# Feed-forward up and gate products with weights as the stationary operand: channels on partitions, no transposes, no copies

**Profiler page.** How to read it: one execution, slowest core, us unless ns; L and a number is a source line. 1 busy time by engine, 2 the same in 40 slices (tenths; PEclk the granted TensorE clock), 3 DMA queues, 4 the chain that set the end, 5 groups by cost and what they waited for, 6 DMA issues and landing times.

```text
span 2366.4 us, 29939 instructions
## 1 busy us (share of the span) xinstructions
PE 2307.8 (98%) x11168; PEld 1911.9 (81%) x11168; DVE 1681.8 (71%) x1865; ACT 985.8 (42%) x1001; POOL 133.8 (6%) x193
## 2 busy tenths in 40 slices
PE   8899999999999999999999999999999999999997
PEld 7788888788878888788888778787888888888886
DVE  6688887877867877778783567885556666666666
ACT  4543443433434334433333356444444434444442
POOL 2011010000000000000001001000000000000000
PEclk9999999999999999999998999999999999999999
DMA  8777776677777778777636545454555555555553
GB/s 288 245 257 249 255 259 213 214 283 263 271 248 282 249 265 284 243 256 276 236 111 189 152 134 164 136 181 143 188 185 191 182 194 182 190 182 190 183 189 107
DMA packets 262123, 503.45 MB, mean 213 GB/s; under 512 B 16801, under 2 KB 70353, under 8 KB 261168
## 3 DMA queue, kind: packets, MB, share of 16 engines
q1 hardware_dynamic: 230656, 382.39, 48.6%
q0 software_dynamic: 31120, 119.14, 14.7%
q10 hardware_dynamic: 288, 1.11, 0.1%
HBM read 498.90 MB, written 3.69 MB: 212 GB/s over the span
## 4 chain that ended last, share of the span: by engine, by line
PE 54%; issue 36%; DVE 4%; DMA 3%; ACT 2%; POOL 0%; SPq 0%; ACTq 0%; DVEq 0%; POOLq 0%
PE pair_t L400 16%; PE pair_t L402 15%; PE pair_t L401 15%; DMA raw<-in_attn_w_in_dram 1%; PE turn L508 1%; PE sc L745 1%; DVE w_lo L394 1%; ACT w_hi L389 1%; DVE m_acc L993 1%; PE sc L737 1%; PE sc L1519 1%; DMA m_raw<-in_w_mod_dram 0%; PE sc L598 0%; PE sc L616 0%; PE turn L1528 0%
## 5 line engine op out<-in xcount | busy, mean ns | idle before, releaser
L394 DVE TENSOR_TENSOR w_lo<-raw,w_hi 128x2048 fp32r<-128x2048 f32 (+1 forms) x371 | 824.4, 2225 | 544.2 <-ACT w_hi L389 539.6
L389 ACT ACTIVATE w_hi<-raw 128x2048 fp32r<-128x2048 f32 (+1 forms) x371 | 691.1, 1864 | 1109.5 <-DMA raw<-in_ret_w_in_dram 365.1
L400 PE MATMUL pair_t<-w_hi,x_hi 128*128 128x512 f32 (+2 forms) x2112 | 825.8, 391 | 11.2 <-DVE w_lo L394 8.3
L402 PE MATMUL pair_t<-w_hi,x_lo 128*128 128x512 f32 (+2 forms) x2112 | 811.7, 384 | 0.0
L401 PE MATMUL pair_t<-w_lo,x_hi 128*128 128x512 f32 (+2 forms) x2112 | 811.3, 384 | 0.0
L400 PEld LDWEIGHTS pair_t<-w_hi,x_hi 128*128 128x128 f32 x2112 | 402.3, 190 | 94.7 <-DVE w_lo L394 11.4
L402 PEld LDWEIGHTS pair_t<-w_hi,x_lo 128*128 128x128 f32 x2112 | 401.8, 190 | 78.7
L401 PEld LDWEIGHTS pair_t<-w_lo,x_hi 128*128 128x128 f32 x2112 | 402.6, 191 | 73.9
L993 DVE SCALAR_TENSOR_TENSOR m_acc<-m_raw,csilu,m_acc 128x1024 f32<-128x1024 f32 x180 | 230.8, 1282 | 5.4 <-DMA m_raw<-in_w_mod_dram 2.0
L400 PE MATMUL pair_t<-w_hi,f_hh 128*128 128x512 f32 x352 | 138.2, 393 | 0.7 <-DVE f_hl L2252 0.7
L402 PE MATMUL pair_t<-w_hi,f_hl 128*128 128x512 f32 x352 | 138.2, 393 | 0.0
(11 more groups left out here) (340 smaller groups left out, 2119.5 us busy)
## 6 DMA issues: line engine op xcount, KB each, us to landing
m_raw<-in_w_mod_dram POOLq DMA_DIRECT2D x96, 1024.0 KB, 6.5
raw<-in_ret_w_in_dram SPq DMA_DIRECT2D x192, 512.0 KB, 4.7
raw<-in_w_up_dram SPq DMA_DIRECT2D x176, 512.0 KB, 4.2
raw<-in_w_down_dram SPq DMA_DIRECT2D x88, 512.0 KB, 4.5
raw<-in_attn_w_in_dram SPq DMA_DIRECT2D x64, 512.0 KB, 4.7
raw<-in_ret_w_out_dram SPq DMA_DIRECT2D x64, 512.0 KB, 4.8
raw<-in_w_in_dram SPq DMA_DIRECT2D x56, 512.0 KB, 4.6
raw<-in_attn_w_out_dram SPq DMA_DIRECT2D x32, 512.0 KB, 5.6
```

The costliest lines, as they stand in the source:

```text
L389: act.activation(chunk(w_hi, c, width), chunk(raw, c, width), ACT.Copy).then_inc(sem("hi"), 1)
L394: v.tensor_tensor(chunk(w_lo, c, width), chunk(raw, c, width), chunk(w_hi, c, width).bitcast(F32), ALU.subtract).then_inc(sem("lo"), 1)
L400: pe.matmul(to, xh, wh, start=start, stop=False)
L402: return pe.matmul(to, xl, wh, start=False, stop=stop)
```

**Old kernel.**

| | us |
|---|---|
| median of 3 runs | 2376.2 |
| lowest and highest | 2370.7 and 2379.89 |
| the profiled execution | 2368.33 |
| its span in the trace | 2366.4 |
| feed-forward layer in the trace, about 1600 to 2366 | 766 |
| busy: PE, PEld, DVE, ACT | 98%, 81%, 71%, 42% |

**Computes.**

```python
def conv_ffn(h, w_up, conv_w, conv_b, w_down):        # D_FF = 5632, conv of width 3 along the tokens
    u, g = jnp.split(h @ w_up, 2, axis=-1)
    u = lax.conv_general_dilated(u, conv_w[:, None, :], window_strides=(1,),
        padding=((CONV_WIDTH - 1, 0),), ..., feature_group_count=D_FF) + conv_b
    return (jax.nn.silu(u) * g) @ w_down
```

**Patch.** Up and gate products swap their operands: 128 x 128 of the weights are stationary, and 256 tokens of the activations move. A block is then 16 x 4 x 3 = 192 matmuls of 256 columns, and the result has channels on partitions, four tiles of 128 channels x 256 tokens in two banks. That is the layout that the taps and the gate multiplication read, so the transposes, the copies to `f_u` and `f_g` and these two tiles go away. The up product stays in `pair[0]`, where ACT and DVE read it for the convolution; the gate product goes to `turn`, where DVE reads it; the chunks of the down product alternate between `pair[1]` and `sc`, and each of them waits for the sum two chunks back. The fills are 20 in place of 28.

```diff
@@ -253,7 +253,6 @@
         at["byte"] = arena
-        f_u, f_g = take("f_u", [NT, CB]), take("f_g", [NT, CB])
         f_c, f_h = take("f_c", [4, T]), take("f_h", [4, T])
         f_par = take("f_par", [4, 4])
         f_hh, f_hl = take("f_hh", [4, T], F32R), take("f_hl", [4, T], F32R)
@@ -277,6 +276,7 @@
         pair = [[bank("pair0_t0"), bank("pair0_t1")], [bank("pair1_t0"), bank("pair1_t1")]]
         turn = [bank("turn0"), bank("turn1")]
         sc = [bank("sc0"), bank("sc1")]
+        f_out = [pair[1], sc]
         S = {}
@@ -425,7 +425,7 @@
                 if after:
                     after(c)
-        def output(pe, b, oh, ol, order, before, after=None, slot=None, half=None):
+        def output(pe, b, oh, ol, order, before, after=None, slot=None, half=None, banks=pair):
             for c in range(CH):
                 before(c)
@@ -434,7 +434,7 @@
                     if half and t == 1:
                         half(c)
                     for k in range(CH):
-                        mm = product(pe, pair[order[c]][t][:, :], oh[:, k, t * P:(t + 1) * P],
+                        mm = product(pe, banks[order[c]][t][:, :], oh[:, k, t * P:(t + 1) * P],
                                      ol[:, k, t * P:(t + 1) * P], c, k, CB, k == 0, k == CH - 1)
                         if k == CH - 1 and t == 1:
                             mm.then_inc(sem("products"), 1)
@@ -1715,12 +1715,25 @@
             def before(c):
                 if c == 0:
                     pe.wait_ge(sem("f_hl"), f)
-                    pe.wait_ge(sem("f_u"), f if last else f + 1)
-                if c == 1:
-                    pe.wait_ge(sem("f_g"), f if last else f + 1)
-                if c >= 2:
-                    pe.wait_ge(sem("f_scaled"), 2 + 4 * (f - 1) + c - 1)
-            output(pe, f_block(f, 0) if last else f_block(f, 2), f_hh, f_hl, [0, 1, 0, 1], before, after)
+                pe.wait_ge(sem("f_scaled"), 2 + 4 * (f - 1) + c - 1)
+            output(pe, f_block(f, 0) if last else f_block(f, 2), f_hh, f_hl, [0, 1, 0, 1], before, after, banks=f_out)
+
+        def project_turned(pe, b, banks, before):
+
+            for c in range(CH):
+                before(c)
+                pe.wait_ge(sem("lo"), CH * b + c + 1)
+                for k in range(CH):
+                    kk = CH * c + k
+                    for m in range(4):
+                        to = banks[m // 2][:, m % 2 * T:(m % 2 + 1) * T]
+                        wh, wl = w_hi[:, c, k, m * P:(m + 1) * P], w_lo[:, c, k, m * P:(m + 1) * P]
+                        pe.matmul(to, wh, x_hi[:, kk, :], start=kk == 0 and m % 2 == 0, stop=False,
+                                  skip_group_check=True)
+                        pe.matmul(to, wh, x_lo[:, kk, :], start=False, stop=False, skip_group_check=True)
+                        mm = pe.matmul(to, wl, x_hi[:, kk, :], start=False, stop=kk == KC - 1,
+                                       skip_group_check=True)
+                mm.then_inc(sem("products"), 1)
         def pe_feed_forward(pe, f):
             first = isinstance(f, int) and f == 0
@@ -1729,34 +1742,15 @@
                 if first:
                     pe.wait_ge(sem("turn_lo"), 24 + 2 * (c + 1))
                 elif c == 0:
-                    pe.wait_ge(sem("f_u"), f)
-                    pe.wait_ge(sem("f_scaled"), 2 + 4 * (f - 1) - 1)
-            project(pe, f_block(f, 0), pair[0], before=u_before)
+                    pe.wait_ge(sem("f_conv"), f)
+            project_turned(pe, f_block(f, 0), pair[0], u_before)
             def g_before(c):
                 if c == 0 and not first:
-                    pe.wait_ge(sem("f_g"), f)
-                    pe.wait_ge(sem("f_scaled"), 2 + 4 * (f - 1))
-
-            def turn_u(c):
-                if c == 0:
-                    pe.wait_ge(sem("f_u"), f + 1)
-                    if not first:
-                        pe.wait_ge(sem("f_conv"), f)
-                    pe_turn_pairs(pe, f_u, "f_u_turned")
-            project(pe, f_block(f, 1), pair[1], before=g_before, after=turn_u)
-
-            def turn_g(c):
-                if c == 0:
-                    pe.wait_ge(sem("f_g"), f + 1)
-                    if not first:
-                        pe.wait_ge(sem("f_h"), f)
-                    for b in range(2):
-                        pe_transposes(pe, sc[b], f_g, [2 * b, 2 * b + 1]).then_inc(sem("f_g_turned"), 1)
-            if first:
-                turn_g(0)
-            else:
-                pe_f_output(pe, f, turn_g)
+                    pe.wait_ge(sem("f_h"), f)
+            project_turned(pe, f_block(f, 1), turn, g_before)
+            if not first:
+                pe_f_output(pe, f)
         def pe_second_block(pe):
             pe_second_attention(pe)
@@ -1767,7 +1761,7 @@
             with pe.Fori(1, FG) as f:
                 pe_feed_forward(pe, f)
             pe.wait_ge(sem("f_conv"), FG)
-            pe_fill(pe, turn[0], 28)
+            pe_fill(pe, pair[0][0], 20)
             pe_f_output(pe, FG)
@@ -1936,28 +1930,14 @@
                 act_f_hi(act, f)
             H(2)
             act.wait_ge(sem("products"), CH * B[0] + 4)
-            if not first:
-                act.wait_ge(sem("f_u_turned"), 2 * f)
-            for t in range(NT):
-                ins = act.activation(f_u[:, t, :], pair[0][t][:, :], ACT.Copy)
-            ins.then_inc(sem("f_u"), 1)
-            H(2)
             act.wait_ge(sem("f_par"), f + 1)
             if not first:
                 act.wait_ge(sem("f_h"), f)
             for k in range(4):
-                if k % 2 == 0:
-                    act.wait_ge(sem("f_u_turned"), 2 * f + k // 2 + 1)
-                ins = act.activation(f_c[:, k, :], turn[k // 2][:, k % 2 * T:(k % 2 + 1) * T], ACT.Identity,
+                ins = act.activation(f_c[:, k, :], pair[0][k // 2][:, k % 2 * T:(k % 2 + 1) * T], ACT.Identity,
                                      bias=f_par[:, k, 3:4], scale=f_par[:, k, 2:3])
             ins.then_inc(sem("f_tap"), 1)
             H(2)
-            act.wait_ge(sem("products"), CH * B[1] + 4)
-            if not first:
-                act.wait_ge(sem("f_g_turned"), 2 * f)
-            for t in range(NT):
-                ins = act.activation(f_g[:, t, :], pair[1][t][:, :], ACT.Copy)
-            ins.then_inc(sem("f_g"), 1)
             act.wait_ge(sem("f_conv"), f + 1)
             act.activation(f_c[:, :, :], f_c[:, :, :], ACT.Silu).then_inc(sem("f_silu"), 1)
             H(len(ahead))
@@ -2253,7 +2233,7 @@
                     .then_inc(sem("f_hl"), 1)
             def sum_rows(b, c):
-                vec_scaled_sum(v, "f_scaled", 2 + 4 * (f - 1) + c, CH * b + c + 1, c, pair[c % 2], f_y, 1,
+                vec_scaled_sum(v, "f_scaled", 2 + 4 * (f - 1) + c, CH * b + c + 1, c, f_out[c % 2], f_y, 1,
                                NT + CH + c + 1 if last else 0)
             if last:
                 low()
@@ -2286,7 +2266,7 @@
             v.wait_ge(sem("f_tap"), f + 1)
             for tap in (1, 2):
                 for k in range(4):
-                    src = turn[k // 2][:, k % 2 * T:(k % 2 + 1) * T - tap]
+                    src = pair[0][k // 2][:, k % 2 * T:(k % 2 + 1) * T - tap]
                     ins = v.scalar_tensor_tensor(out=f_c[:, k, tap:], in0=src, scalar=f_par[:, k, 2 - tap:3 - tap],
                                                  in1=f_c[:, k, tap:], op0=ALU.mult, op1=ALU.add)
                     if tap == 1:
@@ -2302,9 +2282,9 @@
             if not first:
                 v.wait_ge(sem("f_hh"), f)
                 v.wait_ge(sem("f_hl"), f)
+            v.wait_ge(sem("products"), CH * B[1] + 4)
             for b in range(2):
-                v.wait_ge(sem("f_g_turned"), 2 * f + b + 1)
-                ins = v.tensor_tensor(f_h[:, 2 * b:2 * b + 2, :], gview(sc[b][:, :], 2),
+                ins = v.tensor_tensor(f_h[:, 2 * b:2 * b + 2, :], gview(turn[b][:, :], 2),
                                       f_c[:, 2 * b:2 * b + 2, :], ALU.mult)
             ins.then_inc(sem("f_h"), 1)
             if not first:
```

**Forecast.** PE's unbroken row of matmul starts was taken to bound the kernel. The terms -3.9 (group 0), +8.4 (groups 1 to 9), +1.6 (group 10) and +1.6 (tail) sum to +7.7 us, on 2376.2 giving 2384 us; range 2366 to 2402.

**Outcome.** The edit hardly moved the run time (+0.46%).

| | before | after |
|---|---|---|
| median | 2371.39 us (18 runs) | 2382.59 us (18 runs) |
| lowest to highest | 2364.95 to 2379.89 | 2376.08 to 2388.25 |
| ratio | | 1.0046, 95% interval 1.0036 to 1.0057 |
| span of the profiled execution | 2366.4 | 2381.7 |
| first up matmul to the end of the span | 766.0 | 777.4 |

The changed kernel is slower by 0.46%, some 11 us; the forecast was +7.7 us. The last row is the better witness. The kernels of this study run the same code up to the feed-forward layer (but for e12, the last of them), and yet they reached it anywhere between 1600.4 and 1609.9 us (e12 at 1598.0). The layer's own length agrees to a few tenths between kernels that should be alike, but for what the clock does behind an idle PE (experiments 2 and 6).

What follows compares the result with a forecast made beforehand.

Steps and rivals of the forecast that it cites:

- What bounds the kernel: Feed-forward loop: PE never waits, so distance and number of matmul starts make the path; an iteration is 67.31 us.
- Turned products, +1.22 us a block: Up and gate blocks: 192 matmuls 0.1198 us apart, 23.00 us against 21.78; +2.44 us an iteration.
- Transposes, 0.88 us each eight: Feed-forward loop: the 16 transposes a group go from PE's path, saving 1.76 us.
- Copies worth nothing, but for group 0: ACT: 44 copies of 0.585 us go, gaining nothing except in group 0, where PE waits for one.
- group 0 -3.9 us: Boundary of groups 0 and 1: 5.48 us of wait, transposes and slow clock go; -5.48 - 0.88 + 2.44 us.
- The new wait, 0.25 us: Down chunk 2 waits for DVE's first sum: 0.25 us in each of groups 1 to 9, bounds 0 and 0.5.
- Group 10 hangs on the gate product: Last down block waits for f_hl, whose chain follows the gate product; group 10 costs 2.44 - 0.88 = +1.6 us.
- The tail's clock, +1.6 us: Behind the 20 fills PE idles some 3 us; eight matmuls then run at 0.43 us, bounds 0 and 2.
- B: Rival, up and gate products: turned matmuls cost more, 0.1220 to 0.1252 us, total 2393 to 2407 us; chance 0.25.
- C: Rival, up and gate products: weight loads alone set the pace, 0.112 us a start, total 2351 us; chance 0.08.
- D: Rival, loop: PE waits for DVE or loads, such as a late split behind silu; +10 us more, 2394; chance 0.05.
- The number on record: Whole kernel: 2384 us, +0.3%, from +7.7 us on a median of 2376.2; range 2366 to 2402.

Runs made afterwards that it cites:

- e12: The kernel of experiment 7 with the tiles of all four kinds of output products begun 128 bytes behind a multiple of 512; 2359.36 us, ratio 0.9944.
- experiment 2: The kernel before with the up product alone turned, its transposes and copies gone, gate as before; 2377.12 us beside 2374.32.
- experiment 6: The changed kernel with another channel tile order (e4), or with no weights used twice in a row (e5); 2386.22 us beside 2372.84, 2382.47 beside 2374.32.
- experiment 1: The kernel before with each up and gate matmul of 512 columns cut into two of 256, activations still stationary; 2397.07 us beside 2372.84.
- experiment 7: The kernel before with the gate product of group 0 alone turned, into the sc banks; 2367.82 us, ratio 0.9977.
- experiment 5: The kernel before with 12 fills ahead of the transposes of f_g in group 0; 2370.28 us beside 2374.32.
- e3: The kernel of experiment 1: the kernel before with each up and gate matmul cut into two of 256 columns; 2397.07 us beside 2372.84.
- e8: The kernel of experiment 2: the kernel before with the up product alone turned; 2377.12 us beside 2374.32.
- experiment 3: The changed kernel with the first of each sum's two multiplications signalled by itself, so a down chunk's first half waits only for that; 2381.37 us beside 2372.84.
- e11: The kernel of experiment 7 with 64 bytes of padding ahead of f_hh; 2364.46 us beside 2372.87.
- e5: The changed kernel with each tile's three matmuls reordered so no two in a row have the same stationary operand; 2382.47 us beside 2374.32.
- e4: The changed kernel with the four channel tiles in the order 0, 2, 1, 3, so the PSUM bank changes every three matmuls; 2386.22 us beside 2372.84.

**Why the prediction was right, and where its sizes were off.**

**What bounds the kernel.** Right. Adding up starts gave an iteration of 67.31 us before, and the same sum met the iterations of experiments 1, 2 and 7 within 0.03 us. That is shown, not argued: the first two changed terms of the iteration, and it moved by those terms; the third changed none, and it stayed.

**Turned products, +1.22 us a block.** Measured +1.26: the gap was 0.1200, not 0.1198. With 4224 matmuls that is +0.8 us. The same shape in another stage gave the price to 0.2 ns.

**Transposes, 0.88 us each eight.** Right (experiment 2).

**Copies worth nothing, but for group 0; group 0 -3.9 us.** Right in this execution: the first stretch came out at -2.2 against -2.3, and experiment 7 isolates it. I had counted the clock in the boundary, and experiment 5 gives it 1.6 us. That part was a matter of luck: of the three traces that wait for this copy with nothing to fill the wait, before lost the 1.6 us, and e3 and e8 didn't, so I took as fixed what is paid in some executions only.

**The new wait, 0.25 us.** The mechanism and its place were right, the size was low: 0.42 on average, within my bounds of 0 and 0.5. I priced 0.14 us of lateness, and it was 0.31. Half of the difference is the row that I read. Its 11.09 us is the earliest of the ten blocks of before, which go up to 11.31 with a mean of 11.18, as the load of down chunk 3 lands sooner or later; in the nine iterations of after the sum ends 11.07 to 11.33 us behind the start, 11.17 on average. The other half is the 0.13 us from the end of the multiplications to PE's start, for which I had left 0.05. (In after, iterations vary between 68.37 and 68.63 us, with the wait out of the way between 68.05 and 68.06.) A wait whose two sides come in at the same time should be priced from all iterations, not one: the size is +1.5 us of the miss.

**Group 10 hangs on the gate product.** Right: what PE saved in down block 10 didn't bring the last one nearer (30.0 and 30.3 us).

**The tail's clock, +1.6 us.** The mechanism was right and the size low in the profiled execution: 14 slow matmuls and not eight, +2.9 us. I had taken the count of group 0. Experiments 3 and 6 show the same tail at +2.8, +1.6 and +0.4 us, so this term is spread, not fixed; my bounds, 0 and 2, were too narrow at the top.

**The rivals.** B, dearer turned matmuls, didn't come: 0.1200. Its premise was half right. The levels do come with the stationary tile, but not with bank order, and `w_hi` and `w_lo` begin 128 bytes behind a multiple of 512 like `x_hi`. That the turned products met the cheap place was luck: nothing in the forecast rested on it. C, weight loads alone, didn't come, though PEld is busy all the time in the turned products; and experiment 6 shows that the same weights twice in a row are no cheaper. D didn't come: ACT waits 60 us for the taps, and PE still has no wait for a split.

The sum of the three sizes, 0.8 + 1.5 + 1.3, and the 0.3 of the third stretch is 3.9 us, where 3.7 lie between +7.7 and +11.4; each term is rounded to a tenth.

**The number on record.** 2384 us came closer to the measured 2382.59 than the sum deserved, and that is luck: it stood on a median of 2376.2 from three runs, which 18 runs put at 2371.39, and the 4.8 us too much there made up for most of the change's 3.5 us too little.

**What to carry to other kernels.**

Where PE has no waits, price a change by the distance between matmul starts times their number; a layout that saves transposes but doubles the matmuls at half the width loses, if the fixed part times the added matmuls is more than the transposes were. That part was 13 ns here at 512 and at 256 columns; the fills, with 128, stand at 0.112 us, far above 128 columns at 2.4 GHz and 13 ns, so it doesn't reach down to them. Turn only the block whose copy and transposes PE really waits for. When two buffers' waits fall within a few tenths of each other, signal the first half by itself, and look at where small stationary tiles begin in SBUF.

**What the runs showed of the hardware.**

The start of a stationary fp32r tile in SBUF changes the distance between matmul starts. The starts of the tiles below are added up from the tile sizes in the kernel. For 128x128 stationary and 512 moving columns:

| tile | its start, behind a multiple of 256 bytes | between starts, us |
|---|---|---|
| `a_oh`, before | 224 | 0.2343 |
| `r_oh`, before | 0 | 0.2323 |
| `f_hh` and second attention, before | 64 | 0.2291, 0.2289 |
| `x_hi`, before; `f_hh` in e11 | 128 | 0.2269, 0.2265 |
| all four kinds of output products in e12 | 128 | 0.2268 to 0.2272 |

`x_hi` and the tiles of e12 lie 128 behind a multiple of 512, `f_hh` in e11 lies 384 behind one, and both are fast: 128 behind a multiple of 256 was enough. As `r_oh` was well aligned by any power of two up to 256, plain alignment isn't the rule. Why this place is good, and whether it is the place itself or its distance from the moving tile, stays open. At 256 columns only this place was measured.

What follows an idle PE isn't fixed: 2.8 us of idle were followed by 14 matmuls at 1.2 GHz in after, by eight in e5 and by none in e4, all with the same fills; 2.4 us in group 0 of e3 and 2.8 us at the same place in e8 by none, 2.8 us there in before by eight, and 1.75 us at 139 us by eight, behind three at full pace. Why it differs stays open.
